# Masks of a sparse attention moved from TensorE matmuls to VectorE minima, and evictions of two heads from neighbouring PSUM banks

**Profiler page.** The page is one execution under the profiler, slowest core; times in us unless marked ns, Lnnn a source line. Parts: engine busy times, 40 slices in busy tenths (PEclk is TensorE's granted clock), DMA queues, the critical chain, the costliest instruction groups (busy, mean ns, idle before and its releaser), DMA issues.

```text
span 1212.5 us, 19732 instructions; the slowest of 8 cores (1197.6 to 1212.5 us)
## 1 busy us (share of the span) xinstructions
PE 1128.2 (93%) x6037; PEld 481.3 (40%) x6037; DVE 622.4 (51%) x1166; ACT 551.9 (46%) x984; POOL 321.2 (26%) x798
## 2 busy tenths in 40 slices
PE   4998978899988999898999889999999999999996
PEld 2443433233332333333444344444444444444442
DVE  1467757664796612566656786842421432233233
ACT  1467768776899666766210433640131023103200
POOL 6367556540354200000006764510000000000000
PEclk9999989999999899999999999999999999999998
DMA  9627699574488162401648666781252144224011
GB/s 136 103 54 88 88 136 136 112 124 102 89 140 140 69 227 87 88 1 27 182 161 259 219 237 238 256 304 48 75 204 104 70 139 141 104 70 149 26 35 52
DMA packets 33349, 152.10 MB, mean 125 GB/s; under 512 B 4960, under 2 KB 5216, under 8 KB 26976
## 3 DMA queue, kind: packets, MB, share of 16 engines
q1 hardware_dynamic: 26352, 115.57, 28.1%
q0 software_dynamic: 6896, 35.28, 21.2%
HBM read 152.55 MB, written 54.53 MB: 171 GB/s over the span
## 4 chain that ended last, share of the span: by engine, by line
PE 82%; DMA 5%; issue 4%; ACT 4%; DVE 3%; POOL 2%; DVEq 0%; ACTq 0%; POOLq 0%; SPq 0%
PE psum L821 40%; PE psum L987 18%; PE psum L924 5%; PE psum L961 5%; PE psum L883 4%; PE psum L910 4%; PE psum L901 3%; PE psum L872 2%; ACT ptile L1061 1%; DMA w_gs<-w_g 1%; DMA xT<-x_t 1%; DMA sgr<-g_scr 1%; ACT rtmp L1030 1%; DMA g_scr<-sgs 1%; DMA w_cv<-w_cv 1%
## 5 line engine op out<-in xcount | busy, mean ns | idle before, releaser
L821 PE MATMUL psum<-mT,wup 128*128 128x512 bf16 x1024 | 224.8, 380 | 3.1 <-ACT mT L1105 2.3
L987 PE MATMUL psum<-w_dn,upT 128*128 128x512 bf16 x1024 | 221.7, 379 | 0.0
L1061 ACT ACTIVATE ptile<-psum 128x512 bf16<-128x512 f32 (+3 forms) x320 | 145.9, 538 | 48.5 <-PE psum L910 25.4
L821 PEld LDWEIGHTS psum<-mT,wup 128*128 128x128 bf16 x1024 | 100.0, 98 | 123.0 <-issue 5.2
L987 PEld LDWEIGHTS psum<-w_dn,upT 128*128 128x128 bf16 x1024 | 100.2, 98 | 120.8
L1114 ACT ACTIVATE rt<-psum 128x512 bf16<-128x512 f32 x128 | 75.7, 596 | 155.4 <-PE psum L821 153.0
L1275 DVE TENSOR_SCALAR_CACHE_REDUCE junk<-score,tk 128x512 bf16<-128x512 f32 (+6 forms) x70 | 107.9, 1541 | 47.4 <-POOL tk L1465 23.9
L821 PE MATMUL psum<-xT,w_gs 128*128 128x512 bf16 x512 | 122.6, 383 | 7.9 <-DMA w_gs<-w_g 5.8
L1424 POOL TENSOR_SCALAR mv<-mv 128x1 f32<-128x1 f32 (+1 forms) x36 | 12.2, 339 | 416.8 <-DVE mv L1141 412.1
L1396 DVE TENSOR_TENSOR upT<-rt 128x512 bf16<-128x512 bf16 x128 | 56.6, 449 | 125.4 <-ACT rt L1114 123.6
L1126 ACT ACTIVATE nn<-xr,mv 128x1024 f32<-128x1024 f32 x16 | 19.8, 1240 | 182.9 <-DVE mv L1145 182.9
(11 more groups left out here) (116 smaller groups left out, 1400.2 us busy)
## 6 DMA issues: line engine op xcount, KB each, us to landing
wup<-w_up_b SPq DMA_DIRECT2D x32, 1024.0 KB, 5.0
g_scr<-sgs SPq DMA_DIRECT2D x32, 512.0 KB, 4.9
sgr<-g_scr SPq DMA_DIRECT2D x32, 512.0 KB, 5.2
w_up_b<-w_up POOLq DMA_DIRECT2D x16, 512.0 KB, 10.0
w_dn_b<-w_down POOLq DMA_DIRECT2D x16, 512.0 KB, 8.4
w_dn<-w_dn_b SPq DMA_DIRECT2D x8, 1024.0 KB, 9.3
xr<-x SPq DMA_DIRECT2D x16, 512.0 KB, 4.9
h_scr<-nn SPq DMA_DIRECT2D x16, 512.0 KB, 3.7
```

The costliest lines, as they stand in the source:

```text
L821: i = nc.tensor.matmul(p, w(c), x[:, c, :], start=(c == 0), stop=(c == n - 1))
L987: i = nc.tensor.matmul(b.f32, k.upT[f][:, t * 128:(t + 1) * 128], k.w_dn[f // 4][:, f % 4, half * 512:(half + 1) * 512], start=(f == 0), s ...
L1061: nc.scalar.activation(out=k.ptile[:, a % 4, g, 0:n], in_=ps.of(u + (g,)).f32[:, 0:n], func=AF.Exp, scale=0.125).then_inc(*done.on(("exp", ...
```

**Timings so far.**

| what | value |
|---|---|
| median time of 3 runs | 1206.31 us |
| profiled execution, its own time | 1213.52 us |
| its span on the slowest core | 1212.5 us |
| TensorE matmul busy | 1128.2 us (93%), 6037 instructions |
| VectorE busy | 622.4 us (51%) |
| ScalarE busy | 551.9 us (46%) |
| GpSimd busy | 321.2 us (26%) |
| chain that ended last, TensorE's share | 82% |

**Computes.**

```python
# indexer: 8 heads of 64; q_idx, k_idx, w_idx are columns of x @ W_in, k_idx is layer-normed
score[t, s] = sum_h w[t, h] * relu(q_idx[t, h] . LN(k_idx[s])) * scale       # causal
sel, valid  = the 256 keys of largest score of each query t (causal only)
# attention: 8 query heads of 64 over 2 key/value heads, only on the selected keys
att = q . k[sel] * 64 ** -0.5 ; att = where(valid, att, -inf)
y_B = softmax(att) @ v[sel]
# then: mix = (sigmoid(g_A) * (y_A @ P_A) + sigmoid(g_B) * (y_B @ P_B)) @ W_o
# h = LN(alpha x + mix); out = LN(alpha h + W_down relu(W_up h)^2)
```

**Change tried.**

1. Blocks 0 to 2 are masked as block 3 was: the mask matmuls go, and VectorE takes the minimum of the exponentials and the mask (0 or 3e38) in place in `ptile` for all blocks.
2. `sc` takes two neighbouring PSUM banks, (0, 1) or (2, 3), and one ScalarE instruction takes the exponentials of both heads. `ixa` does the same with its two index heads, and one relu instruction empties both.
3. Banks: scores and index logits only from those two pairs (`choose`), value accumulators from 4, 6 and 7, the index sum from 5, everything else from all eight.
4. The planner gives a TensorE unit of the same tile shape as the last (row halves, column halves, whole) 20 ranks of preference, and charges 0.1 us in its model for a change of shape; its other estimates are set anew.
5. What waited for the score matmuls of a block before writing its mask buffer anew waits for the minima. `pv` signals once for both of its sums.

`RING` is 4, as before, and `GROUP` is 1, so that the loops over `GROUP` do one key tile at a time.

```diff
@@ -112,8 +111,14 @@
     def of(self, group):
         return self.groups[group]
 
-
-CLIPPED = (3,)
+    def both(self, group, n):
+
+        b = self.groups[group].number
+        return self.psum[:, b * 512:b * 512 + 1024].rearrange("p (g n) -> p g n", g=2)[:, :, 0:n]
+
+
+RING = 4
+GROUP = 1
 
 
 def ix_cols(i, kc):
...
@@ -211,7 +222,7 @@
     for i in (2 * p, 2 * p + 1):
         units.append(("dw", i))
         for kc in range(n_kc(i)):
-            units += [("ixa", i, kc, hh) for hh in range(4)] + [("rl", i, kc, h) for h in range(8)] + [("ixb", i, kc, h) for h in range(8)] + [("ixe", i, kc)]
+            units += [("ixa", i, kc, hh) for hh in range(4)] + [("rl", i, kc, hh) for hh in range(4)] + [("ixb", i, kc, h) for h in range(8)] + [("ixe", i, kc)]
         units.append(("range", i))
     return units
 
...
@@ -374,14 +385,14 @@
     elif kind == "ixa":
         _, i, kc, hh = u
         n, m = ix_cols(i, kc), i // 4
-        part("pe", 1.5 * mm(n), [("any", ("kit", kc)), ("any", ("qi", hh, m)), ("pe", ("ixb",) + before(IX, IX_AT[i, kc, 2 * hh + 1], RELUS))], take=[("ixl", i, kc, 2 * hh), ("ixl", i, kc, 2 * hh + 1)])
+        part("pe", mm(n) + 0.02, [("any", ("kit", kc)), ("any", ("qi", hh, m)), ("pe", ("ixb",) + before(IX, IX_AT[i, kc, 2 * hh + 1], RELUS))], take=[("ixl", i, kc, 2 * hh), ("ixl", i, kc, 2 * hh + 1)])
     elif kind == "rl":
-        _, i, kc, h = u
-        after = [("pe", ("ixa", i, kc, h // 2)), ("pe", ("ixb",) + before(IX, IX_AT[i, kc, h], RELUS))]
-        part("any", evict_us(ix_cols(i, kc)), after, frees=[("ixl", i, kc, h)])
+        _, i, kc, hh = u
+        after = [("pe", ("ixa", i, kc, hh))] + [("pe", ("ixb",) + before(IX, IX_AT[i, kc, 2 * hh + e], RELUS)) for e in range(2)]
+        part("any", evict_us(2 * ix_cols(i, kc)), after, frees=[("ixl", i, kc, 2 * hh), ("ixl", i, kc, 2 * hh + 1)])
     elif kind == "ixb":
         _, i, kc, h = u
-        after = [("any", ("rl", i, kc, h)), ("pool", ("dw", i))]
+        after = [("any", ("rl", i, kc, h // 2)), ("pool", ("dw", i))]
         if h > 0:
             after.append(("pe", ("ixb", i, kc, h - 1)))
         part("pe", mm(ix_cols(i, kc)), after, take=[("sacc", i, kc)] if h == 0 else [])
...
@@ -407,30 +418,27 @@
     elif kind == "mk":
         _, i, j0 = u
         m, nb = i // 4, min(8, i + 1 - j0)
-        free = all_on("pe", at_all("sc", [m - 2])) if m > 1 else []
+        free = all_on("dve", at_all("sc", [m - 2])) if m > 1 else []
         part("pe", nb * 0.06, [("dve", ("mask", i))] + free, take=[u])
         part("any", evict_us(128 * nb, 2), [("pe", u)] + free, frees=[u])
     elif kind == "sc":
         _, m, hp, j = u
         n = at_cols(m, j)
-        after = [("any", ("q", hp, m)), ("any", ("k", j // 4)), ("dve", ("const",)), ("pe", ("pv",) + before(AT, AT_AT[m, hp, j], 4))]
+        after = [("any", ("q", hp, m)), ("any", ("k", j // 4)), ("pe", pv_before(m, hp, j))]
         masked = [("any", ("mk", i, j0)) for i in range(max(2, 4 * m), 4 * m + 4) for j0 in range(0, i + 1, 8)]
-        if m in CLIPPED:
-            part("dve", 0.2 + n / 960, [("act", u)] + masked)
-        else:
-            after += masked
-        part("pe", (1.5 if m in CLIPPED else 3.5) * mm(n), after, take=[u + (0,), u + (1,)])
-        part("act", 2 * act_us(n), [("pe", u), ("pe", ("pv",) + before(AT, AT_AT[m, hp, j], 4))], frees=[u + (0,), u + (1,)])
+        part("dve", 0.2 + n / 960, [("act", u), ("dve", ("const",))] + masked)
+        part("pe", mm(n) + 0.02, after, take=[u + (0,), u + (1,)])
+        part("act", act_us(2 * n), [("pe", u), ("pe", pv_before(m, hp, j))], frees=[u + (0,), u + (1,)])
     elif kind == "pv":
         _, m, hp, j = u
-        after = [("dve" if m in CLIPPED else "act", ("sc", m, hp, j)), ("any", ("v", j // 4))]
+        after = [("dve", ("sc", m, hp, x)) for x in range(j, j + GROUP)] + [("any", ("v", x // 4)) for x in range(j, j + GROUP)]
         if j > 0:
-            after.append(("pe", ("pv", m, hp, j - 1)))
-        part("pe", 2.2 * mm(at_cols(m, j)), after, take=[("acc", m, hp, 0), ("acc", m, hp, 1)] if j == 0 else [])
+            after.append(("pe", ("pv", m, hp, j - GROUP)))
+        part("pe", sum(2 * mm(at_cols(m, x)) + 0.02 for x in range(j, j + GROUP)), after, take=[("acc", m, hp, 0), ("acc", m, hp, 1)] if j == 0 else [])
     elif kind == "dn":
         _, m, hp = u
         n = 4 * m + hp
-        part("dve", 1.8, [("pe", ("pv", m, hp, 4 * m + 3)), ("dve", ("ym", (n - 1) // 4, (n - 1) % 4))])
+        part("dve", 1.8, [("pe", ("pv", m, hp, 4 * m + 4 - GROUP)), ("dve", ("ym", (n - 1) // 4, (n - 1) % 4))])
     elif kind == "ym":
         part("dve", 0.75, [("dve", ("dn",) + u[1:])], frees=[("acc",) + u[1:] + (g,) for g in range(2)])
     elif kind == "cw":
...
@@ -540,20 +548,15 @@
 
 
 DMA_RATE = 0.18
+SAME_SHAPE = 20
+BANKS = {"sc": (0, 1, 2, 3), "ixl": (0, 1, 2, 3, 4), "acc": (4, 6, 7), "sacc": (5,)}
 URGENT = ("bis", "mask", "mk", "range", "ixe", "dn", "ym", "dw")
 EARLY = ("const", "xl", "x", "ki", "kn", "kit", "qi", "q", "k", "v", "ixa", "ixb", "sc", "pv", "cc", "cu", "cb", "mk")
 
 
-def banks_for(group):
-
-    kind = group[0]
-    if kind == "acc":
-        return (6, 7, 0, 1, 2, 3, 4)
-    if kind == "sacc":
-        return (5,)
-    if kind in ("wo", "hT", "up", "down") or kind == "pp":
-        return tuple(range(8))
-    return (0, 1, 2, 3, 4, 6, 7)
+def shape_of(unit):
+
+    return {"sc": "rows", "ixa": "rows", "pv": "columns"}.get(unit[0], "whole")
 
 
 class Plan:
...
@@ -599,12 +603,13 @@
                     if ready[key] > now:
                         soonest = min(soonest, ready[key])
                         continue
-                    if best is not None and rank[key] >= rank[best]:
+                    place = rank[key] - (SAME_SHAPE if e == "pe" and shape_of(key[1]) == shape else 0)
+                    if best is not None and place >= best_place:
                         continue
                     chosen = self.choose(parts[key].take, bank_free, now)
                     if chosen is None:
                         continue
-                    best, banks = key, chosen
+                    best, best_place, banks = key, place, chosen
                 if best is None:
                     continue
                 began = True
...
@@ -617,6 +622,9 @@
                 for g, b in zip(x.take, banks):
                     self.bank[g] = b
                     bank_free[b] = float("inf")
+                if e == "pe" and shape_of(x.unit) != shape:
+                    us += 0.1
+                    shape = shape_of(x.unit)
                 end = now + us
                 lag = x.lag
                 if x.mb:
...
@@ -647,9 +655,12 @@
     @staticmethod
     def choose(groups, bank_free, now):
 
+        if groups and groups[0][0] in ("sc", "ixl"):
+            pairs = [(b, b + 1) for b in (0, 2) if bank_free[b] <= now and bank_free[b + 1] <= now]
+            return min(pairs, key=lambda x: max(bank_free[x[0]], bank_free[x[1]]), default=None)
         taken = []
         for g in groups:
-            usable = [b for b in banks_for(g) if bank_free[b] <= now and b not in taken]
+            usable = [b for b in BANKS.get(g[0], range(8)) if bank_free[b] <= now and b not in taken]
             if not usable:
                 return None
             taken.append(min(usable, key=lambda b: bank_free[b]))
...
@@ -899,32 +910,23 @@
             pe.wait_ge(*by(("k", j // 4)).at(("k", j // 4)))
             for g in range(2):
                 nc.tensor.matmul(banks[g].f32[:, 0:n], k.kT[64 * g:64 * g + 64, j * 128:(j + 1) * 128], k.qT[m][64 * g:64 * g + 64, hp, c0:512],
-                                 start=True, stop=m in CLIPPED).then_inc(*done.on(u + (g,)))
-            if m not in CLIPPED:
-                for i_ in range(max(2, 4 * m), 4 * m + 4):
-                    for j0 in range(0, i_ + 1, 8):
-                        pe.wait_ge(*by(("mk", i_, j0)).at(("mk", i_, j0)))
-                if m == 0:
-                    pe.wait_ge(*dve.at(("mask0",)))
-                for g in range(2):
-                    nc.tensor.matmul(banks[g].f32[:, 0:n], k.ident, k.maskT[m % 2][:, j, c0:512], start=False, stop=True).then_inc(*done.on(u + (g,)))
+                                 start=True, stop=True).then_inc(*done.on(u + (g,)))
             done.name(u)
         elif kind == "pv":
-            _, m, hp, j = u
-            n = at_cols(m, j)
-            if j == 0:
-                for g in range(2):
-                    bank(("acc", m, hp, g))
-            pe.wait_ge(*by(("v", j // 4)).at(("v", j // 4)))
+            _, m, hp, j0 = u
+            if j0 == 0:
+                for s in range(2):
+                    bank(("acc", m, hp, s))
             pe.wait_ge(*dve.at(("ones",)))
-            pt = k.ptile[:, AT_AT[m, hp, j] % 4, :, 0:n]
-            for s in range(2):
-                for g in range(2):
```

(96 more changed lines are left out.)

1 line of the change is left out of this document (removed).

**Effect.** Faster: a run takes 1.5% less time than it did.

The changed kernel takes 1189.77 us (median) against 1207.15 us of the kernel before in the same sessions: a ratio of 0.985, 95% interval 0.9819 to 0.9882. That is 17 us less where 43 us less was forecast. Each of the two medians takes in one slow execution, with the cores of one die at a lower clock, and without these, as in all ratios here, the medians are 1188.65 and 1206.31 us, 17.7 us apart. The profiled execution took 1188.65 us, its span on the slowest core is 1187.5 us. The profiled execution of before, at 1213.52 us, was 6 us above its kernel's median, so the two profiles stand 25 us apart where the medians stand 17 apart. The mean of the cores' spans, 1206.5 us before and 1181.1 us after, fell by 25 us too. The metric is the slowest core: after, it stands 5 to 8 us above the mean of the cores, and before 4 us on the average of 24 further executions.

A forecast was written before the change was run, and what follows sets the result against it. The prediction took TensorE to bound the kernel where the change acts, in the first 600 us. Sum: 1206 - 43 (masks) - 10 (shape changes) + 10 (new waits) = 1163 us, range 1142 to 1192.

The forecast's parts named there:

- Masks off TensorE are worth 43 us of its work: Blocks 0 to 2: dropping two mask matmuls per unit in 96 units saves 43 us of TensorE, 32 us from full units.
- Preferring the last shape spares some 100 further changes, 10 us: TensorE order: preferring the shape used last spares some 100 further shape changes at 0.1 us each, about 10 us.
- TensorE's time saved early shortens the whole, less 10 us for new waits: First 600 us: saved TensorE time shortens the kernel, less 10 us because TensorE waits more for evictions.
- Busy eight tenths or more, with filler at hand: First 600 us: TensorE busy eight tenths or more in nearly every slice, gate and convolution projections as filler, so TensorE bounds.
- the way to the other side: Broken pairs and delaying minima return the saved 50 us as idle TensorE with 10 more: 1215 us; within 2% given 0.16.
- The joint evictions save a start of 170 ns each, 27 us over the exponentials and as much over the relus: ScalarE and VectorE: each joint eviction saves a start, some 27 us over 160 exponential pairs, as much over 152 relu pairs.
- The minima cost VectorE about 55 us and it bears them: VectorE takes on 96 minima, 60 at 685 ns, about 55 us; busy 36.7 of 50 us, it bears that with some waits.
- Pairs of banks cost 10 us of waits: Score and index banks only as two pairs, accumulators from three banks: TensorE waits more for evictions, 10 us taken off.

**Why the prediction was right in its direction and wrong in its size.**

The main cause, outright: the change took the forecast amount of work off TensorE, but in the index and attention stages between 125 and 450 us TensorE was already waiting in short turns for ScalarE and VectorE (31.0 us idle of 325), and with less to do between those waits its granted clock fell. Of 53.8 us of work removed (core means: span less idle time less what the clock took), 21.1 us went to the lower clock, 0.99 before and 0.97 after, and 7.3 us to more idle time; 25 us were left in the mean of the cores and 17 us in the medians, which go by the slowest core. With matmuls of no use put in where the mask matmuls had been, the order unchanged, the kernel grew by 24 us for 49 us of work (its clock took 12.1 us less and its idle time was 10.9 us shorter), and the mean clock of the cores at 130 to 138 us was 0.83 where the changed kernel had 0.57. The Trainium skill, "TensorE: Matmul & The Clock Gate", section "A second HAM failure mode: psum-queue depth-cycling", tells of a kernel, cycling through its PSUM banks, in which TensorE pauses so often between groups of matmuls that its clock swings between its two levels. The trace agrees with such a swing: the slowest core's clock was 1.00 at 114 to 122 us, 0.91 in the next 8 us with TensorE busy for 4.55 of them, and then 0.50. With the masks moved and nothing else changed the clock took 22.8 us more than before, while ScalarE waited for gate stores as long as before (3.9 us a core for 3.6), so this needs no stop for a store. Such stops do lower the clock too: with everything changed but the masks it took 12.7 us more than before, and in the changed kernel four buffers for these stores instead of two gave 6.7 us of it back.

Point by point:

- *Masks off TensorE are worth 43 us of its work.* Right as work: with the masks moved and nothing else changed 43.3 us went. Wrong as time: that kernel took 1210.04 us beside 1210.14 us for the kernel before. The 0.1 us for a change of tile shape, in that sum, was read from the trace of before: the score pair at 465.35 us and its mask pair start 0.32 us apart, two value pairs of one shape, at 464.81 and 465.03 us, 0.22 us. The Trainium skill, "TensorEngine Tiling (Array Packing)", section "Key Properties", says that a change of tiling mode drains TensorE. The trace agrees, with that 0.1 us.
- *Preferring the last shape spares some 100 further changes, 10 us.* The size is near, the count too high. The trace has 142 changes of shape fewer after, and 66 of them go with the mask matmuls alone; so 76 are the preference's, 8 us at 0.1 us. Everything but the move of the masks took 15.1 us of work away, with 46 changes fewer, so part of that has another source, not known. That kernel's time was as before all the same, ratio 0.9992: the clock took back 12.7 us, and ScalarE's waits for gate stores had grown to between 16.8 and 29.4 us by core. How much of the time these stores cost was not tested there.
- *TensorE's time saved early shortens the whole, less 10 us for new waits.* This is the step that failed. "Busy eight tenths or more, with filler at hand" was taken for a bound. The work saved was right in sum, 53.8 us for 53, and more idle time took 7.3 us where 10 were taken off; the clock's 21.1 us stood nowhere in the sum, though the windows of before already showed 0.93 and 0.94 in three stretches of 50 us. That saved time could come back as idle TensorE was named only as the way to the other side.
- *The joint evictions save a start of 170 ns each, 27 us over the exponentials and as much over the relus.* It was no term of the sum, and too high by more than half. The exponentials' busy time fell from 145.9 to 135.5 us, 10.4 us. By head, relus went from 474 to 442 ns on ScalarE and from 594 to 546 ns on VectorE, some 11 us in all. Instructions that follow each other closely overlap their starts: 224 evictions of 512 columns took 116.7 us, 521 ns each and not the 603 ns of one.
- *The minima cost VectorE about 55 us and it bears them.* 58.6 us (39.9 to 98.5 us). It does not quite bear them: with each minimum cut to 64 columns a head the kernel was 0.6% faster, some 7 us, both with two store buffers and with four.
- *Pairs of banks cost 10 us of waits.* Not seen: with joint evictions and pairs but the mask matmuls kept, TensorE's idle time was 81.0 us, 84.6 us before. That the changed kernel idles 7.3 us more is near these 10 us by luck, since with four buffers for the gate stores it idles 85.6 us.
- *Not in the sum at all:* gate stores. The planner fits gates in as filler and ScalarE, in order, holds relus and bisection counts behind a store that is late. With two more buffers, order unchanged, the time was 1175.75 us, 17 us less by the ratios to the kernel before and 14 us less by the medians; the forecast was 1163 us. The kernel before waited for stores too, 3.6 us a core against 8.3 us after, so only part of this can belong to the change; four buffers in the kernel before were not tried.

Left open: the planner's new order moves the fillers forward (the last gate eviction at 425 us, 495 us before) and the index work back (last index matmul 405 us, 375 us before), and between 410 and 434 us the changed kernel has TensorE waiting for exponentials and minima at a clock of 0.60 to 0.71 with only one convolution projection beside it. How much of the clock's 21 us comes from this order and its stores, and how much from the matmuls gone, was not taken apart; the unused matmuls put in regained 12.1 us of it. The kernel with the masks alone moved was planned anew as well, so its order differs from that of before.

**What to carry to other kernels.**

TensorE was busy for nine tenths of the stage here (31.0 us idle of 325), in short turns, and was not bound by its columns alone: 49 us of them put in cost 24 us. Before counting on matmuls saved there, look at the granted clock in narrow windows and at the many short waits, and see whether what TensorE waits for (evictions here, stores behind ScalarE) gets shorter too; a matmul that goes from between two waits may free nothing and, as here, cost clock. With two buffers for a store that shares the DMA engines with bulk copies, ScalarE was held up for 12 us at once; count the slowest store (18.8 us in the changed kernel, 27.7 us with four buffers), not the median (4.0 and 5.5 us).

**What the runs showed of the hardware that was not expected.**

- Adding work kept TensorE's clock: two unused matmuls ahead of each score pair took the granted clock at 130 to 138 us from 0.57 to 0.83 as the mean of the cores, and from 0.50 to 1.00 from the slowest core of the one kernel to that of the other. TensorE was busy 5.8 of those 8 us in both; in the 8 us before them it was busy 4.55 us without the extra matmuls and 6.07 us with them.
- One ScalarE instruction over two neighbouring PSUM banks, 1024 columns, takes 1020 ns against 603 ns for 512 alone, but 224 single ones, mostly in close sequence, had taken 521 ns of busy time each: the gain is 63 ns a pair (979 ns against 1042 ns of busy time), not 170 ns.
- A minimum of 128x1024 in bf16 took 685 ns on the mean in block 3 alone and 739 ns over all blocks, at a median of about 680 ns in both; single ones took up to 1753 ns. With the masks moved and nothing else changed the mean over all blocks was 686 ns, though one minimum took 1879 ns. What held those up was not looked into.
